# Moving the coefficients of repeated expert choices onto one row of a PEER gather

**Profiler page.** One profiled execution on the slowest core, in us unless ns is written; L12 is line 12 of the kernel. 1 busy time (PEld: TensorE's weight loads), 2 busy tenths in 40 slices (PEclk: granted clock), 3 DMA queues, 4 the chain that ended last, 5 costly groups with the idle time before them and its releaser, 6 DMA issues.

```text
span 472.4 us, 4348 instructions; the slowest of 8 cores (468.1 to 472.4 us)
## 1 busy us (share of the span) xinstructions
PE 251.9 (53%) x1610; PEld 94.0 (20%) x1610; DVE 125.9 (27%) x246; ACT 32.8 (7%) x58; POOL 66.5 (14%) x73
## 2 busy tenths in 40 slices
PE   0599899757856656656665643200000007576573
PEld 0385363214622212000022311100000001000000
DVE  0323111001300000000020350689989970000001
ACT  2411210000010000200000010000010001000000
POOL 3000000000000000000000047014434435341000
PEclk9997998899965555555567665655555556667659
DMA  8999999999999999999999999999999999999981
GB/s 238 336 334 346 340 341 347 332 327 336 343 346 343 346 348 296 341 343 347 338 348 344 339 311 344 340 345 339 343 349 307 339 343 342 335 335 332 328 312 43
DMA packets 22636, 154.54 MB, mean 327 GB/s; under 512 B 3469, under 2 KB 3725, under 8 KB 3857
## 3 DMA queue, kind: packets, MB, share of 16 engines
q1 hardware_dynamic: 13104, 94.51, 59.3%
q0 software_dynamic: 9216, 59.31, 36.9%
q10 hardware_dynamic: 296, 0.45, 0.3%
HBM read 161.80 MB, written 0.26 MB: 343 GB/s over the span
## 4 chain that ended last, share of the span: by engine, by line
DMA 42%; SPq 34%; PE 9%; issue 9%; DVE 4%; ACT 1%; DVEq 0%; POOLq 0%; ACTq 0%
SPq L226 33%; DMA ring<-weights 16%; DMA ring<-expert_v,v_idx 15%; DMA ring<-expert_u,idx 8%; PE ps L314 3%; PE ps L281 2%; DMA x_nat<-x_window 2%; DVE xnT L760 1%; PE ps L304 1%; PE ps L446 1%; PE ps L321 0%; ACT x_nat L470 0%; PE ps L294 0%; PE ps L407 0%; PE ps L435 0%
## 5 line engine op out<-in xcount | busy, mean ns | idle before, releaser
L446 PE MATMUL ps<-ring,x_nat 128*32 128x512 f32 x256 | 52.2, 916 | 114.8 <-DMA ring<-expert_v,v_idx 114.7
L281 PE MATMUL ps<-ring,xnT 128*32 128x256 f32 (+1 forms) x512 | 72.3, 589 | 28.5 <-DMA ring<-weights 28.5
L253 POOL DMA_INDIRECT ring<-expert_u,idx x32 | 30.2, 942 | 306.4 <-DVE idx L724 263.5
L760 DVE SCALAR_TENSOR_TENSOR xnT<-ring,ps 128x2048 f32<-128x2048 f32 x32 | 71.1, 2283 | 3.6 <-DMA ring<-expert_u,idx 3.3
L407 PE MATMUL ps<-ring,mixT 128*32 128x512 f32 x128 | 30.7, 1050 | 18.4 <-DMA ring<-weights 18.4
L281 PEld LDWEIGHTS ps<-ring,xnT 128*32 128x32 f32 (+1 forms) x512 | 25.2, 147 | 75.5 <-issue 73.4
L446 PEld LDWEIGHTS ps<-ring,x_nat 128*32 128x32 f32 x256 | 7.4, 132 | 160.3 <-issue 160.3
L262 POOL DMA_INDIRECT ring<-expert_v,v_idx x32 | 31.6, 989 | 50.0 <-DVE xnT L760 26.3
L281 PE MATMUL ps<-ring,work 128*32 128x256 f32 x256 | 24.6, 533 | 20.5 <-DMA ring<-weights 20.5
L786 DVE TENSOR_TENSOR work<-ps,g_final 128x512 f32<-128x512 f32 x1 | 0.7, 693 | 76.2 <-ACT work L539 76.2
L281 PEld LDWEIGHTS ps<-ring,work 128*32 128x32 f32 x256 | 9.9, 143 | 35.2 <-issue 34.0
(11 more groups left out here) (164 smaller groups left out, 155.7 us busy)
## 6 DMA issues: line engine op xcount, KB each, us to landing
ring<-weights SPq DMA_DIRECT2D x88, 1024.0 KB, 33.7
x_nat<-x_window SPq DMA_DIRECT2D x2, 1024.0 KB, 9.1
ring<-expert_u,idx POOLq DMA_INDIRECT x32, 29.5
ring<-expert_v,v_idx POOLq DMA_INDIRECT x32, 37.3
smalls<-small ACTq DMA_DIRECT2D x1, 297.5 KB, 7.6
out<-work SPq DMA_DIRECT2D x1, 128.0 KB, 1.8
out<-work ACTq DMA_DIRECT2D x1, 128.0 KB, 1.9
sxT<-gains ACTq DMA_DIRECT2D x1, 18.0 KB
```

What stands on the lines that cost most here:

```text
L253: pool.indirect_dma_start(ring[:, slot(n), :], None, expert_u, bass.IndirectOffsetOnAxis(ap=idx[:, g, k:k + 1], axis=0))\
L281: last = nc.tensor.matmul(ps[g * rows_of:(g + 1) * rows_of, bank, 0:width], lhs(k, g), w[:, kk * 1024 + g * width:kk * 1024 + (g + 1) * wi ...
L446: last = nc.tensor.matmul(ps[b * OWN:(b + 1) * OWN, 4, :], spread[:, g, k, :], v[:, b * BLOCK:(b + 1) * BLOCK], start=False, stop=g == 1 a ...
L760: nc.vector.scalar_tensor_tensor(out=products[k % 2], in0=u, scalar=1.0, in1=x_rep, op0=ALU.mult, op1=ALU.mult, accum_out=dots[:, g, k:k + ...
```

**Timings so far.**

| | us |
|---|---|
| time, median of 3 runs | 472.91 (472.63 to 474.54) |
| profiled execution, its own time | 474.13 |
| profiled execution, span of the slowest core | 472.4 |
| spans of the 8 cores | 468.1 to 472.4 |
| PE / DVE / ACT / POOL busy | 251.9 / 125.9 / 32.8 / 66.5 |

**Reference program.**

```python
def peer_ffn(xn, w_query, sub_keys_1, sub_keys_2, expert_u, expert_v):
    q = (xf @ w_query).reshape(t, PEER_HEADS, D_KEY)          # 8 heads, 256
    s1 = jnp.einsum('thd,nd->thn', q1, sub_keys_1)            # 128 keys each
    s2 = jnp.einsum('thd,nd->thn', q2, sub_keys_2)
    v1, i1 = lax.top_k(s1, PEER_TOPK)                         # 16
    v2, i2 = lax.top_k(s2, PEER_TOPK)
    sc, ci = lax.top_k(all sums v1 + v2, PEER_TOPK)           # 16
    idx = i1[a] * N_KEYS + i2[b]
    gate = softmax(sc)
    u = jnp.take(expert_u, ib, axis=0)                        # rows of 2048 float32
    act = gelu(jnp.einsum('td,thkd->thk', xb, u))
    vv = jnp.take(expert_v, ib, axis=0)
    return jnp.einsum('thk,thkd->td', gb * act, vv)
```

**Patch.** The choices of the first half (2048 on a core, in a 128 x 16 layout) are looked up by value. `find_shares(0)` looks for each in the list of the first half's own choices (a match at another place than its own counts), `find_shares(1)` looks in the list of the second half's. TensorE and ScalarE lay these lists out on all partitions, four banks of 512 for each half. At most four places for each partition and each of the two lists are taken. Such a choice gives its coefficient to the place that was found: TensorE multiplies a 128 x 128 matrix (`to_row`: which row, times the coefficient) with a 128 x 512 one (`to_column`: which choice number and token) and adds the product to `spread` of that half. The giver's own coefficient is multiplied by zero (`alone`). The row numbers of the `expert_v` gathers are now set past the table where the row's whole 32-column line of `spread` is zero, and so they follow from the mixed `spread` and no more from the coefficients. The dots of `expert_u` stay as they are, in number and size. The order on VectorE is changed: one dot of the second half stands ahead of `weigh(0)`, two more ahead of `pick_rows(0)`.

```diff
+SHARES = 4
+NAMED_BANKS = ((4, 7, 6, 4), (4, 5, 6, 7))
+SPREAD_BANKS = (5, 7)
...
+        turned = sxT[:, :, :].rearrange("p k m -> p (k m)")
+        named = (turned, work[:, D - TOPK:2 * D - TOPK])
+        own_names, named_or_own = work[:, 2 * D - TOPK:2 * D], work[:, D - TOPK:2 * D]
+        to_column = [t.rearrange("p (r n) -> p r n", r=SHARES) for t in (turned, work[:, D:2 * D])]
+        to_row = [rows[:, 2 * i:2 * i + 2, :].rearrange("p a t -> p (a t)").rearrange("p (r m) -> p r m", m=P)
+                  for i in range(2)]
...
+                pool.wait_ge(sx_done, 4)
+                pool.iota(own_spot, [[P, TOPK]], base=P, channel_multiplier=1,
+                          allow_small_or_imprecise_dtypes=True).then_inc(spots_known, 1)
+                pool.iota(count, [[1, TOPK * OWN]], base=0, channel_multiplier=0,
+                          allow_small_or_imprecise_dtypes=True).then_inc(spots_known, 1)
+
+                def routes(i):
+
+                    pool.wait_ge(shares_found, i + 1)
+                    pool.wait_ge(spots_known, 2)
+                    for r in range(SHARES):
+                        last = nc.gpsimd.tensor_scalar(to_row[i][:, r, :], place[:, 0:P], share_f[i][:, 1, r:r + 1], None, ALU.is_equal)
+                    last.then_inc(routes_ready, 1)
+                    for r in range(SHARES):
+                        last = nc.gpsimd.tensor_scalar(to_column[i][:, r, :], count, share_f[i][:, 2, r:r + 1], None, ALU.is_equal)
+                    last.then_inc(routes_ready, 1)
+
                 for g in range(2):
                     for k in range(TOPK):
+                        if g == 1 and k == HALF:
+                            routes(1)
                         if k % HALF == 0:
                             pool.wait_ge(idx_ready, 2 * g + k // HALF + 1)
                         n = u_tile(g, k)
@@ -254,6 +300,8 @@
                             ring[:, slot(n), :], None, expert_u,
                             bass.IndirectOffsetOnAxis(ap=idx[:, g, k:k + 1], axis=0))\
                             .then_inc(gathered[slot(n)], 16)
+                    if g == 0:
+                        routes(0)
                 for g in range(2):
                     pool.wait_ge(v_idx_ready, g + 1)
                     for k in range(TOPK):
...
+                def name_quarter(g, i):
+
+                    pe.wait_ge(idx_ready, 2 * g + i // 2 + 1)
+                    bank = NAMED_BANKS[g][i]
+                    for k in range(4):
+                        last = nc.tensor.matmul(ps[:, bank, k * P:(k + 1) * P],
+                                                idx_f[:, g, 4 * i + k:4 * i + k + 1].broadcast_to([P, P]), ident,
+                                                start=True, stop=True)
+                    last.then_inc(idx_named, 1)
+
+                def name_first_half():
+                    pe.wait_ge(s_copied, 1)
+                    name_quarter(0, 0)
+                    name_quarter(0, 1)
+
+                def name_second_half():
+                    name_quarter(0, 2)
+                    pe.wait_ge(names_copied, 1)
+                    name_quarter(0, 3)
+
                 pe.wait_ge(xn2T_ready, 1)
                 for g in range(2):
-                    project(f"query{g}", lambda k, h: xn2T[:, k % 4, k // 4 * OWN:(k // 4 + 1) * OWN], NH, 4 + g)
+                    project(f"query{g}", lambda k, h: xn2T[:, k % 4, k // 4 * OWN:(k // 4 + 1) * OWN], NH, 4 + g,
+                            after=({}, {4: name_first_half, 5: name_second_half})[g])
                     pe.wait_ge(q_copied, g + 2)
                     for c in range(2):
                         last = nc.tensor.transpose(ps[:, 4 + g, T + c * P:T + (c + 1) * P],
...
+                pe.wait_ge(names_copied, 4)
+                pe.wait_ge(s_copied, 2)
+                for i in range(4):
+                    name_quarter(1, i)
+
+                pe.wait_ge(names_copied, 5)
                 nc.tensor.matmul(ps[:, 4, :], ident, x1, start=True, stop=False, skip_group_check=True)
+
+                def main_part(g, start, stop):
+                    pe.wait_ge(main_ready, g + 1)
+                    return nc.tensor.matmul(ps[:, SPREAD_BANKS[g], :], ident,
+                                            spread[:, g, :, :].rearrange("p k t -> p (k t)"), start=start, stop=stop,
+                                            skip_group_check=True)
+
+                def shared_part(g, start, stop):
+                    pe.wait_ge(shares_ready, g + 1)
+                    for r in range(SHARES):
+                        last = nc.tensor.matmul(ps[:, SPREAD_BANKS[g], :], to_row[g][:, r, :], to_column[g][:, r, :],
+                                                start=start and r == 0, stop=stop and r == SHARES - 1,
+                                                skip_group_check=True)
+                    return last
+
+                pe.wait_ge(names_copied, 8)
+                main_part(0, True, False)
+                shared_part(0, False, True).then_inc(mixed, 1)
+                shared_part(1, True, False)
+
                 for g in range(2):
                     pe.wait_ge(spread_ready, g + 1)
                     for k in range(TOPK):
+                        if g == 0 and k == 4:
+                            main_part(1, False, True).then_inc(mixed, 1)
...
                     nc.scalar.activation(gate[:, g, :], gate[:, g, :], ACT.Exp).then_inc(soft_out, 1)
+                    for i in range(4):
+                        act.wait_ge(idx_named, 4 * g + i + 1)
+                        nc.scalar.activation(named[g][:, i * BLOCK:(i + 1) * BLOCK], ps[:, NAMED_BANKS[g][i], :], ACT.Copy)\
+                            .then_inc(names_copied, 1)
                 for g in range(2):
                     act.wait_ge(dotted, TOPK * (g + 1))
                     nc.scalar.activation(acts[:, g, :], dots[:, g, :], ACT.Gelu).then_inc(acts_ready, 1)
+                    act.wait_ge(mixed, g + 1)
+                    nc.scalar.activation(spread[:, g, :, :].rearrange("p k t -> p (k t)"), ps[:, SPREAD_BANKS[g], :], ACT.Copy)\
+                        .then_inc(spread_ready, 1)
...
+                def find_shares(i):
+
+                    dve.wait_ge(names_copied, 4 * (i + 1))
+                    table = (named[0], named_or_own)[i]
+                    for half in (slice(0, HALF), slice(HALF, TOPK)):
+                        last = nc.vector.max_index(spot_i[i][:, half], idx_f[:, 0, half], table)
+                    chain(last)
+                    chain(nc.vector.tensor_scalar(spot_f[i], spot_i[i], float(P), None, ALU.add))
+                    if i == 0:
+                        dve.wait_ge(spots_known, 1)
+                        chain(nc.vector.tensor_tensor(key[i], spot_f[i], own_spot, ALU.not_equal))
+                        chain(nc.vector.tensor_tensor(key[i], key[i], spot_f[i], ALU.mult))
+                    else:
+                        chain(nc.vector.scalar_tensor_tensor(out=key[i], in0=spot_f[i], scalar=float(P + TOPK * P),
+                                                             in1=spot_f[i], op0=ALU.is_lt, op1=ALU.mult))
+                        chain(nc.vector.tensor_tensor(key[i], key[i], alone[0], ALU.mult))
+                    chain(nc.vector.max(top_key[i], key[i]))
+                    chain(nc.vector.tensor_scalar(share_key[i][:, 0, :], top_key[i][:, 0:SHARES], 0.5, None, ALU.max))
+                    nc.vector.tensor_scalar(alone[i], key[i], share_key[i][:, 0, SHARES - 1:SHARES], None, ALU.is_lt)
+                    nc.vector.tensor_tensor(same_key[i], key[i].unsqueeze(1).broadcast_to([P, SHARES, TOPK]),
+                                            share_key[i][:, 0, :].unsqueeze(2).broadcast_to([P, SHARES, TOPK]), ALU.is_equal)
+                    chain(nc.vector.tensor_copy(share_i[i][:, 2, :], share_key[i][:, 0, :]))
+                    nc.vector.tensor_scalar(share_i[i][:, 0, :], share_i[i][:, 2, :], 7, None, ALU.logical_shift_right)
+                    chain(nc.vector.tensor_scalar(share_i[i][:, 1, :], share_i[i][:, 2, :], P - 1, None, ALU.bitwise_and))
+                    chain(nc.vector.tensor_copy(share_f[i][:, 0:2, :], share_i[i][:, 0:2, :]))
+                    nc.vector.tensor_scalar(share_f[i][:, 2, :], share_f[i][:, 0, :], float(OWN), TOKEN_AHEAD, ALU.mult, ALU.add)\
+                        .then_inc(shares_found, 1)
+
+                def give_shares(i):
+
+                    chain(nc.vector.tensor_tensor(share_acts[i], same_key[i],
+                                                  acts[:, 0, :].unsqueeze(1).broadcast_to([P, SHARES, TOPK]), ALU.mult))
+                    chain(nc.vector.tensor_reduce(share[i][:, 0, :], share_acts[i], AX_X, ALU.add))
+                    dve.wait_ge(routes_ready, 2 * (i + 1))
+                    nc.vector.tensor_tensor(to_row[i], to_row[i], share[i][:, 0, :].unsqueeze(2).broadcast_to([P, SHARES, P]),
```

(73 more changed lines are left out.)

**Outcome.** Run time stayed within half a per cent, down by 0.27%.

The changed kernel takes 0.9973 of the time before (95% interval 0.9961 to 0.9984): medians of 472.33 us against 473.79 us, 20 runs each. 466.2 us had been predicted, with a range of 461 to 471 us.

What follows compares the result with a forecast made beforehand. The prediction took the kernel to be bound by its transfers almost to the end. With VectorE's added work hidden beside them, 275 saved rows worth 6.7 us gave 472.9 - 6.7 = 466.2 us, range 461 to 471.

Steps and rivals of the forecast that it cites:

- the added work should fit beside the transfers, with some 7 us to spare: On VectorE: the second half's row numbers, ready near 411 us, precede their need at about 419 us, so the saving survives.
- row numbers at 411 us: On VectorE: the dots end near 404 us and the second half's expert_v row numbers are ready near 411 us.
- needed at 419 us: In the gathers: second-half numbers are needed once the first half's expert_v tiles land, about 387 + 16 x 2.0 = 419 us.
- where 313 us was put: On VectorE: start of the 32 expert_u dots, read as running from 313 to 389 us before the change.
- the 275 rows of the forecast: In the expert_v gathers: 275 first-half rows saved, worth 6.7 us, put above even choice because choices are uneven.
- The rival in the prediction: VectorE falls 15 us or more behind the estimate, transfers run dry, about 478 us; chance of slower 0.08.
- 15 us for the dots alone: On VectorE: added work moves the end of the 32 dots from 389 us to near 404 us.
- an even draw gave 205: In the expert_v gathers: choices evenly spread on 16384 experts would save about 205 rows, 5.0 us.
- 0.0245 us a row: In the expert_v gathers: transfer cost of one 8 KB row, from rows landing between 387 and 464.5 us.

**Why the prediction was wrong.**

The direction was right (faster), the size was not: 6.7 us were forecast and 0.27% was measured, 1.5 us of 473.8.

- **Main cause.** The added work was not hidden on one half of the chip. The change adds two searches on VectorE; the first looks up each choice in a list of the first half's choices (its "names"), which TensorE and ScalarE lay out, and GpSimd then builds the matrices that move the coefficients (its "routes"). On cores 0 to 3 the first search began at 296 to 298.5 us instead of the 284 to 287 us of cores 4 to 7, because TensorE's work or its signals come late there. So the second half's row numbers were ready at 414 to 417 us instead of 405 to 407 us and the transfers ran dry, on core 1 by 6.6 us against a core of the other half. With all the work kept and no row saved the kernel took 1.0091 of before, with the whole loss on the late half. With the first search, its routes and its names left out the kernel took 0.9893 of before, beside 1.0009 for the full change on the same chip, although fewer rows were saved.
- **The step that failed** is "the added work should fit beside the transfers, with some 7 us to spare": row numbers at 411 us, needed at 419 us. It failed at both ends. The numbers were reckoned for one core; on four of eight cores the first search starts about 12 us late and pushes the second half's choices and all 32 dots (VectorE's products with the `expert_u` tiles) behind it (first dot at 321 to 323 us, where 313 us was put), and the numbers came at 414 to 417 us. And 419 us was the need of the kernel before. On balance the rows saved are rows of the first half, so its tiles are through sooner: the 275 rows of the forecast would have brought the need to 419 - 6.7 = 412 us and left 1 us to spare, not 7. In the traces the first half's last row landed at 414 to 416 us on cores 4 to 7. On core 1 no gather was issued from 412.2 to 416.9 us, and the transfers ran dry there. Numbers that came before 419 us were late all the same.
- **What hid the second error on the other half.** There the numbers came at 405 to 407 us and not at 411 us, so 8 to 10 us were to spare after all. That part of the sum came out by luck, by two errors that cancel.
- **The warning in the trace of before** was a wait of ScalarE marked "remote", on cores 0 to 3, that ended 3.4 us after TensorE's recorded end on core 0. Core 7, from which the dots and the waits were read, has none.
- **Another place where transfers hang on VectorE.** The sum counted only the need for the second half's numbers. But a gather also needs the slot that a dot frees, 16 places earlier, so the late dots held back `expert_u` tiles too, with GpSimd's routes (8.5 us with no gather issued, on all cores) in between: on core 0 the last `expert_u` tile landed at 388.6 us instead of 383.5 us before. With no row saved, this was the only stretch in which the transfers of a late core (core 6) ran dry.
- **The rival in the prediction** (VectorE falls 15 us or more behind the estimate, the transfers run dry, 478 us) was this mechanism, for half the chip, and 3 to 6 us behind the estimate were enough. It had named Gelu, the routes and the mixing as sources of the delay. The wait for the names was the one that grew.
- **The amount of added work was less than put.** From the first dot to the second half's row numbers VectorE took 77.7 us before and 93.2 us after on core 4, so 15.5 us more. The forecast had 15 us for the dots alone (7 us for the second search, 8 us for sharing and picking), and its 411 us lie 21 us behind the 390.4 us of core 7 before. One search of 2048 values took 2.29 us, where 2.3 us was estimated.
- **The rows saved were fewer than put.** 229 a core in the mean, 200 to 254, where 275 were put and an even draw gave 205. At 0.0245 us a row that is 5.6 us instead of 6.7 us. This term alone would have kept the time inside the range.
- **On the other half the forecast came true in its size.** Cores 4 to 7 ended at 464.8 us instead of 472.1 us in the profiled executions, 7.3 us less, where 216 rows explain 5.3 us; the other 2 us are not explained.

**What to carry to other kernels.**

A kernel on eight cores ends with its slowest, and a change that uses up slack has to find that slack on every core, so read the waits of one core of each half before spending it. When a change shortens the work that hides something, take the saving off the deadline too: here the rows saved were the very transfers that the added work had to fit beside. Where an engine works through a fixed row of instructions without pause, what delays its start arrives at its end: moving the search from before the choices to behind them gave 0.9985 of before, no gain, and a shorter row gave 0.9895 on the same chip. The part of a saving that costs the critical engine most for each row saved can be worth leaving out: here two thirds of the rows gave 1% and all of them 0 to 0.3%.

**What the runs showed of the hardware.**

On four cores of one half of the chip, between 283 and 300 us, TensorE's signals came up to 9 us later than the recorded end of the work (core 2 after the change), and its instructions were issued 0.7 us apart instead of 16 in 1.07 us. It is cores 0 to 3 on the first chip and cores 4 to 7 on the two others. In the one run in which the first gathers no longer ran beside the last weight tiles, the first search waited 1.6 to 4.6 us on all cores. Not everything was alike on the halves in that run: the traces hold 3101 to 3163 semaphore events a core on cores 4 to 7 and 3274 to 3277 on cores 0 to 3, a gap that the other runs show too, each on its late half. What in the gathers delays TensorE, why it takes one half only, and what the missing events have to do with it, is open; no run tells it.
